# A GpSimd loop that subtracts weight halves, with and without three waits between its parts

### What is the reference?

```python
for layer in range(DEPTH):                      # DEPTH = 2
    h = rmsnorm(x, attn_norm[layer])
    proj = h @ w_in[layer]
    ...
    y_a = diff_attention(...) @ w_a[layer]
    y_b = hgrn2_bidirectional(...) @ w_b[layer]
    merged = sigmoid(gate_a) * y_a + sigmoid(gate_b) * y_b
    x = x + merged @ w_o[layer]
    h = rmsnorm(x, ffn_norm[layer])
    x = x + (silu(h @ w_gate[layer]) * (h @ w_up[layer])) @ w_down[layer]
x = rmsnorm(x, final_norm)
...
y_attn = sliding_window_attention(q, k, v, sinks, rel_bias) @ w_attn_branch
```

### Which lines change?

Three waits on GpSimd are taken out, and the four calls of `low_parts` become one over the same pairs. GpSimd still waits for `hi_done` of each unit. Nothing else is changed.

```diff
         pool.wait_ge(lo_done.sem, 2 + lo_done.credit)
-        low_parts(1, U_GATES)
-        for l in range(DEPTH):
-            pool.wait_ge(lev_up.sem, lev_up.at(l, 10))
-            low_parts(l * U_LAYER + U_GATES, (l + 1) * U_LAYER + U_GATES if l < DEPTH - 1 else un(V_WA)[0])
-        pool.wait_ge(l_p.sem, 8)
-        low_parts(un(V_WA)[0], ALL_PAIRS)
+        low_parts(1, ALL_PAIRS)
```

### Where does the old version spend its time?

The page is one execution under the profiler, slowest core; times in us unless marked ns, Lnnn a source line. Parts: engine busy times, 40 slices in busy tenths (PEclk is TensorE's granted clock), DMA queues, the critical chain, the costliest instruction groups (busy, mean ns, idle before and its releaser), DMA issues.

```text
span 2316.7 us, 29361 instructions
## 1 busy us (share of the span) xinstructions
PE 2281.1 (98%) x11681; PEld 1863.2 (80%) x11681; DVE 1253.1 (54%) x1573; ACT 839.1 (36%) x1018; POOL 879.3 (38%) x200
## 2 busy tenths in 40 slices
PE   8999999999999999999999999999999999999998
PEld 7789777888888888897778888887888777888887
DVE  5795444653446755954455544477565653620533
ACT  5343335332222333333353322222335644422322
POOL 1442233443443444332333444444433333443343
PEclk9999999999999999999999999999999999999999
DMA  6432223444446544422244444446782334444542
GB/s 151 89 76 55 55 63 83 91 94 104 92 94 140 139 94 90 89 56 52 58 91 91 92 95 104 91 110 149 152 174 57 74 76 88 91 91 91 107 102 73
DMA packets 193151, 218.13 MB, mean 94 GB/s; under 512 B 14609, under 2 KB 165273, under 8 KB 192409
## 3 DMA queue, kind: packets, MB, share of 16 engines
q1 hardware_dynamic: 192856, 216.63, 42.8%
q10 hardware_dynamic: 192, 0.05, 0.0%
HBM read 206.92 MB, written 9.73 MB: 94 GB/s over the span
## 4 chain that ended last, share of the span: by engine, by line
PE 49%; issue 34%; POOL 9%; DVE 3%; DVEq 1%; DMA 1%; SPq 1%; ACT 1%; ACTq 0%; POOLq 0%
PE psG L365 15%; PE psG L366 15%; PE psG L367 15%; POOL w_lo L2818 9%; PE psH L661 2%; DMA raw<-in_w_in_dram 1%; SPq L2017 1%; DVE tab L1754 1%; DVEq L1382 0%; PE psH L2209 0%; ACT w_hi L358 0%; PE psH L686 0%; PE psH L2173 0%; DVE x2t L2787 0%; DVE s L1754 0%
## 5 line engine op out<-in xcount | busy, mean ns | idle before, releaser
L2818 POOL TENSOR_TENSOR w_lo<-raw,w_hi 128x2048 fp32r<-128x2048 f32 x184 | 872.5, 4742 | 1418.0 <-ACT w_hi L358 1357.8
L365 PE MATMUL psG<-h_hi,w_hi 128*128 128x512 f32 x1644 | 650.9, 396 | 11.2 <-DVEq L1382 4.7
L358 ACT CAST w_hi<-raw 128x2048 fp32r<-128x2048 f32 x184 | 351.2, 1909 | 813.9 <-PE psG L367 793.1
L366 PE MATMUL psG<-h_lo,w_hi 128*128 128x512 f32 x1644 | 642.1, 391 | 0.0
L367 PE MATMUL psG<-h_hi,w_lo 128*128 128x512 f32 x1644 | 641.6, 390 | 0.0
L365 PEld LDWEIGHTS psG<-h_hi,w_hi 128*128 128x128 f32 x1644 | 309.6, 188 | 93.8 <-issue 28.5
L367 PEld LDWEIGHTS psG<-h_hi,w_lo 128*128 128x128 f32 x1644 | 309.6, 188 | 65.7
L366 PEld LDWEIGHTS psG<-h_lo,w_hi 128*128 128x128 f32 x1644 | 309.8, 188 | 63.8 <-issue 1.4
L2755 DVE TENSOR_TENSOR hq<-r 128x512 f32<-128x512 f32 x32 | 85.0, 2694 | 148.6 <-ACT r L2526 148.6
L365 PE MATMUL psG<-hid_hi,w_hi 128*128 128x512 f32 x352 | 138.5, 394 | 2.0 <-POOL w_lo L2818 2.0
L367 PE MATMUL psG<-hid_hi,w_lo 128*128 128x512 f32 x352 | 137.7, 391 | 0.0
(11 more groups left out here) (489 smaller groups left out, 3236.7 us busy)
## 6 DMA issues: line engine op xcount, KB each, us to landing
raw<-in_w_in_dram SPq DMA_DIRECT2D x121, 512.0 KB, 6.4
raw<-in_w_gate_dram SPq DMA_DIRECT2D x44, 512.0 KB, 6.3
raw<-in_w_up_dram SPq DMA_DIRECT2D x44, 512.0 KB, 6.0
raw<-in_w_down_dram SPq DMA_DIRECT2D x32, 512.0 KB, 6.5
raw<-in_w_ff_in_dram SPq DMA_DIRECT2D x32, 512.0 KB, 6.1
raw<-in_w_ff_out_dram SPq DMA_DIRECT2D x32, 512.0 KB, 6.0
raw<-in_w_o_dram SPq DMA_DIRECT2D x16, 512.0 KB, 5.8
raw<-in_w_down_dram SPq DMA_DIRECT2D x16, 384.0 KB, 5.3
```

Of the source, the lines that this page charges most:

```text
L358: act.copy(w_hi[:, s, :], raw[:, s, :]).then_inc(hi_done.sem, 1)
L365: pe.matmul(out, a_hi, b_hi, start=first, stop=False)
L366: pe.matmul(out, a_hi, b_lo, start=False, stop=False)
L2818: pool.tensor_tensor(w_lo[:, s, :], raw[:, s, :], w_hi[:, s, :].bitcast(F32), ALU.subtract)\
```

### How fast was the old version?

| what | value |
|---|---|
| median of 3 runs | 2318.31 us (2313.91 to 2320.55) |
| time of the profiled execution | 2318.46 us |
| its span, first to last instruction | 2316.7 us |
| TensorE busy | 2281.1 us (98%), 11681 matmuls |
| VectorE, ScalarE, GpSimd busy | 1253.1, 839.1, 879.3 us |
| mean granted TensorE clock | 0.994 |

### What was predicted before the run?

The prediction took TensorE, busy 98% of the span, as the bound. Waits of 2 x 2.85 + 1.95 = 7.65 us plus clock falls of 3.2 us gave 10.85 us over 2318.46, so 2329.3 us, range 2322 to 2334 us.

### Faster or slower?

The edit hardly moved the run time (+0.38%).

| | before | after |
|---|---|---|
| median | 2318.31 us | 2326.64 us |
| seven runs each, lowest to highest | 2313.91 to 2321.62 us | 2324.25 to 2331.92 us |
| profiled execution, span | 2318.46, 2316.7 us | 2326.16, 2324.4 us |
| mean granted TensorE clock | 0.994 | 0.995 |

The ratio of the times is 1.0038, with an interval from 1.0028 to 1.0047: slower by 0.38%, or some 8.8 us (6.5 to 10.9 us by the interval).

What follows compares the result with a forecast made beforehand.

Steps and rivals of the forecast that it cites:

- What bounds the kernel: Whole kernel: TensorE, busy 98% of the span, is the bound; removing GpSimd's waits can give back almost nothing.
- rival 3: Early load slot shrinks TensorE's waits for low parts, at most 4.6 us: 2313.9 us at best; chance 0.03.
- The levels, 2 x 2.85 us: Level eight, both layers: subtraction delays VectorE's products on QQ, so TensorE waits 2.85 us at `mate_pe` in each.
- strict rule: Shared SBUF ports: blocked instruction runs its full length after GpSimd ends; 0.45 us more over three places, not adopted.
- The attention, 1.95 us: Second block, attention step 7: subtraction delays the 128 x 4 instruction on the maximum, costing TensorE 1.95 us.
- The clock, 2 x 1.6 us: TensorE's clock falls after both level waits, 1.6 us each, 3.2 us together; none in the second block.
- rival 1: The same waits of 7.65 us, but the clock holds: 2326.1 us; chance 0.16.
- the forecast with two: Waits plus two clock falls, at the levels: 2329.3 us; chance 0.70 for one to three falls.
- the chance of 0.77: Whole kernel: chance given to the changed kernel being slower by over 0.3%, above 2325.3 us.
- Rival 2: VectorE goes first, GpSimd is held off: 2318.5 us, or 2320.4 us if only the levels escape; chance 0.08.
- Rival 4: The change does nothing because GpSimd would have been late anyway; excluded by the prediction, no separate chance given.

### Why the prediction held, and where it did not

**What bounds the kernel: held.** The low parts that come sooner gave nothing: TensorE's waits for them are 4.6 us in five before and after, so rival 3 is out.

**The levels, 2 x 2.85 us: held, but for 0.15 us each.** GpSimd 0.08 us behind the cast, 1.54 us ahead of VectorE, the first product at 4.1 us, the pair at 5.26 us (2.91 us of lateness forecast, 2.90 us measured) all came as worked out. From the start of the products on QQ to the first load of `mate_pe` it was 5.08 us before (186.78 to 191.86) and is 7.93 us now: 2.85 us. TensorE's first matmul lost a little less, 2.70 us, because it now starts 0.03 us behind its load where it started 0.18 us behind before. The price should have been taken from the matmul and not from the load: 0.3 us of the sum in all.

The Trainium skill, page SBUF — State Buffer, section Who interferes with whom, read strictly as the prediction does, would have put the first product's end a full length behind GpSimd's; the trace has 184.04 + 4.12 = 188.16, which is 1.08 us behind GpSimd's end at 187.08, so the rows' value and not the strict rule's was right here too.

**The attention, 1.95 us: held.** From the 128 x 4 instruction to the transposes it is 6.35 us instead of 4.40 us, that is 1.95 us; the run that has this wait alone out measured 0.09%, 2.1 us (0.2 to 4.2 us).

**The clock, 2 x 1.6 us: the step that failed.** The prediction wrote: "I take a fall at the two level waits, whose 2.85 us are well over the 2.03 us". The price of a fall was right: from 192.97 to 196.61 us nine steps between pairs of `mate_pe`'s matmuls took 3.64 us, and at the steady 0.22 us a step they take 2.0, so 1.6 us. The number of falls was not. Counted over the ten profiled executions of these kernels, one per kernel and three of the changed one:

| TensorE's wait | length, us | followed by a fall |
|---|---|---|
| low part, near 1977 us | 1.29 to 1.30 | 0 of 10 |
| L2145, and the low part near 1610 us where it was short | 1.30 to 1.86 | 0 of 4 |
| L2242, attention step 7 | 2.03 to 2.17 | 0 of 5 |
| low part, near 1610 us | 2.03 to 2.06 | 4 of 8 |
| L686, the new waits | 2.53 to 2.56 | 4 of 10 |
| longer ones made by the experiments (L686, L700, L2145, L365) | 2.94 to 4.05 | 7 of 7 |
| start of the first layer, L365 | 4.71 to 4.72 | 9 of 9 |

So the one fall in the profile of before was not a rule for waits of its length: the same wait has it in half of the executions. The two level waits had 0.8 falls per execution instead of two, by a count of ten waits, worth 1.3 us instead of 3.2. With 2 x 2.70 + 1.95 = 7.35 us of waits this makes 8.6 us, and the medians differ by 8.3; that they come so close is in part luck, since the old falls come and go as well. The length of a wait does not decide alone either. Left out of the table is the wait at L2269 near 1946 us: it is 1.88 us long, shorter than those at L2242 behind which the clock held, and lies at a slow stretch in all ten executions. It stands behind 24 matmuls onto 128 x 2, and in most executions the clock was down before it ended. Timeline and stretch of TensorE in the kernel before:

```profile
1941.83 2.73 PE L2258 MATMUL psH<-ones,sq_y 128*128 128x2 f32 x24
1946.44 2.08 PE L2269 MATMUL psH<-spread,ones 128*128 128x512 f32 x2 [1.88 <-ACT spread L2509]
...
1948.00:1952.00 4.00, 0.51 (x1) 0.50 0.57 130
```

There was a slip in the comparison as well: 2.03 us is the matmul's account and 2.85 us the loader's; the matmul's own wait at `mate_pe` is 2.55 us.

**Rivals and range.** The time lies between rival 1, with no fall (2326.1 us), and the forecast with two, almost at rival 1, and within the range; 0.38% slower is on the side that had the chance of 0.77. Rival 2 is out because GpSimd came 1.54 us ahead of the products, and the run that starts GpSimd beside them shows that VectorE's being first would not have been enough here. Rival 4 is out by the three new waits.

**Not foreseen: a wait for a load by way of ScalarE.** The prediction bounded what a load could do by the 4.6 us of waits for low parts. The wait at L2145 is not among them: it is for ScalarE, which stands there behind the cast of a unit whose load has just landed. The timeline of ScalarE in the changed kernel:

```profile
1697.36 1.91 ACT L358 CAST w_hi<-raw 128x2048 fp32r<-128x2048 f32 x1 [11.40 <-DMA raw<-in_w_in_dram]
```

The wait was 0.2 us before and between nothing and 3.4 us in the other runs, and in the profile of after it came to as much as the missing fall near 1610 us had given. Whether the two are linked is not shown (in six executions without that fall this wait was between nothing and 3.4 us, in four with it between nothing and 1.3 us). Why the load lands when it does was not tried.

### What carries over to other kernels?

Before freeing an engine that is off the path, look at what it will run beside: here the three waits cost nothing by themselves, and kept a subtraction away from VectorE instructions on SBUF tiles that stop while it runs and that TensorE waits for. Price such a collision as the rest of the other engine's instruction, and look for the reader behind it. Neither a later start within the row of products nor shorter pieces took it away here; another order, in which what TensorE waits for comes before the exposed work, did so at the one place where it was tried, near 58 us. Give a clock fall behind a wait a chance, not a yes or no, unless several executions show it.

### What did the runs show of the hardware?

- Between two VectorE products on 128 x 1024 that stand one behind the other, GpSimd gets in after the first (185.71 us, 5.49 us), though in the changed kernel's first layer a subtraction that starts at 169.38 us, beside four such products in a row from 169.19 to 173.82 us, took 9.06 us, as in the earlier trace rows: it was held off over all four. What decides between the two was not found.
- A VectorE instruction of 0.22 us on 128 x 64 stops for a GpSimd subtraction just as a long one does: 4.56 us.
- Not every VectorE instruction stops. In the changed kernel the masked copies out of PSUM took 0.73 to 0.74 us each from 173.88 us on, beside the end of that subtraction of 9.06 us (0.72 to 0.73 us before, from 189.17 us on, where none ran), and the maximum (L2682) took 1.22 us at 1866.70 us beside the one of 1865.47 us, as long as before at 1862.45 us, where none ran.
- TensorE waits of the same length to 0.03 us, in the same place of the same kernel, were followed by 1.2 GHz in one execution and by 2.4 GHz in the next (0.57, 1.00 and 1.00 behind the first layer's wait in three executions).
